# Feed-forward matmuls in another order: token tiles, or output halves, taken in turn

## The edit

In gate/up chunks 2 to 10 of each layer, the two token tiles of a piece become one step, `mm_both`, in which tile 0 and tile 1 alternate matmul by matmul. It waits at its start for both tiles' inputs and, on a new chunk, for both banks. In a down piece of one token tile the two output halves alternate. The other calls of `mm` have one output and keep their order. The number of matmuls and their operands stay the same.

```diff
+    def mm_both(i, lhs, uses, start, stop, ready):
+
+        while lo_waiting and lo_waiting[0] <= i:
+            split_lo()
+        split_lo()
+        if freed[0]:
+            freed[0] -= 1
+            split_hi()
+        split_lo()
+        plan.append(("mm_both", i, lhs, uses, start, stop, ready))
+        release[i] = ("filled", uses[-1]) if stop else ("used", count.next("used"))
+        freed[0] += 1
...
             use = [gu_bank() for _ in range(TT)]
-            for t in range(TT):
-                gate_up(c, t, 0, use[t], t == TT - 1)
+            mm_both(at[("gu", c, 0)], ("act", 0), use, True, False, [turned[t, 0] for t in range(TT)])
             if c > 2:
                 for t in range(TT):
                     turn_hid(c - 1, t)
+            mm_both(at[("gu", c, 1)], ("act", 4), use, False, True, [turned[t, 1] for t in range(TT)])
             for t in range(TT):
-                gate_up(c, t, 1, use[t], t == TT - 1)
+                hid[c, t] = use[t]
+                plan.append(("hidden", c, t, use[t], count.next("hid")))
...
-                    for o, (use, c0, width, start, stop) in enumerate(outs):
-                        for k in range(nk):
-                            xh = hi[lhs][:, k0 + k, t * P:(t + 1) * P]
-                            xl = lo[lhs][:, k0 + k, t * P:(t + 1) * P]
-                            for p, (a, w) in enumerate(((xh, wh), (xh, wl), (xl, wh))):
+                    for k in range(nk):
+                        xh = hi[lhs][:, k0 + k, t * P:(t + 1) * P]
+                        xl = lo[lhs][:, k0 + k, t * P:(t + 1) * P]
+                        for p, (a, w) in enumerate(((xh, wh), (xh, wl), (xl, wh))):
+                            for use, c0, width, start, stop in outs:
                                 ins = pe.matmul(bank[use[0]][:, 0:width], a, w[:, k, c0:c0 + width],
                                                 start=start and k == 0 and p == 0,
                                                 stop=stop and k == nk - 1 and p == 2)
-                        if use in full:
-                            ins.then_inc(filled[use[0]], 1)
+                                if use in full and k == nk - 1 and p == 2:
+                                    ins.then_inc(filled[use[0]], 1)
...
+                elif kind == "mm_both":
+                    _, i, (lhs, k0), uses, start, stop, ready = step
+                    _, nk, cols = pieces[i]
+                    for lb, ln in ready:
+                        pe.wait_ge(drained[lb], ln)
+                    pe.wait_ge(lo_done, i + 1)
...
+                    if start:
+                        for use in uses:
+                            take(use)
+                    for k in range(nk):
+                        for p, (x_part, w) in enumerate(((hi, wh), (hi, wl), (lo, wh))):
+                            for t, (b, n) in enumerate(uses):
+                                ins = pe.matmul(bank[b][:, 0:cols], x_part[lhs][:, k0 + k, t * P:(t + 1) * P],
+                                                w[:, k, :], start=start and k == 0 and p == 0,
+                                                stop=stop and k == nk - 1 and p == 2)
+                                if stop and k == nk - 1 and p == 2:
+                                    ins.then_inc(filled[b], 1)
+                    if not stop:
+                        ins.then_inc(piece_used, 1)
```

More of the change, by code:

```diff
@@ L1018, in _ @@
                                                 stop=stop and k == nk - 1 and p == 2)
-                        if use in full:
-                            ins.then_inc(filled[use[0]], 1)
+                                if use in full and k == nk - 1 and p == 2:
+                                    ins.then_inc(filled[use[0]], 1)
                     if frees:
+                        ins.then_inc(piece_used, 1)
[5 more added lines that the diff above has]
+                    pe.wait_ge(lo_done, i + 1)
+                    wh = weights(w_hi, i, HI_SLOTS).rearrange("p (k n) -> p k n", k=nk)
+                    wl = weights(w_lo, i, HI_SLOTS).rearrange("p (k n) -> p k n", k=nk)
+                    if start:
[10 more added lines that the diff above has]
+                    if not stop:
                         ins.then_inc(piece_used, 1)
```

## The program it belongs to

```python
def _swiglu(x, w_gate, w_up, w_down):
    hid = jax.nn.silu(jnp.einsum('bsd,df->bsf', x, w_gate)) * jnp.einsum('bsd,df->bsf', x, w_up)
    return jnp.einsum('bsf,fd->bsd', hid, w_down)

def reference(x, ...):
    x = _layer_norm(x, ln_in_g, ln_in_b)
    for l in range(DEPTH):            # DEPTH = 2
        mix = _mixer(x, w_in[l], b_f[l], w_pa[l], w_pb[l], w_pc[l], w_o[l])
        x = _layer_norm(DN_ALPHA * x + mix, ln1_g[l], ln1_b[l])
        ffn = _swiglu(x, w_gate[l], w_up[l], w_down[l])      # D_FF = 2816
        x = _layer_norm(DN_ALPHA * x + ffn, ln2_g[l], ln2_b[l])
    return x
```

## Where the time went without the edit

| | |
|---|---|
| time, median of 3 | 906.3 us |
| lowest, highest | 905.82, 906.94 us |
| span of the profiled execution | 905.5 us |
| TensorE matmul busy | 869.5 us, 96% |
| VectorE busy | 534.9 us, 59% |
| ScalarE busy | 396.6 us, 44% |
| share of the chain that ended last: TensorE, VectorE | 85%, 7% |
| granted TensorE clock in the feed-forward stretch 330 to 380 us | 1.00 |

### One profiled run, no edit

How to read it: one execution, slowest core, us unless ns; L and a number is a source line. 1 busy time by engine, 2 the same in 40 slices (tenths; PEclk the granted TensorE clock), 3 DMA queues, 4 the chain that set the end, 5 groups by cost and what they waited for, 6 DMA issues and landing times.

```text
span 905.5 us, 10788 instructions
## 1 busy us (share of the span) xinstructions
PE 869.5 (96%) x4148; PEld 711.6 (79%) x4148; DVE 534.9 (59%) x814; ACT 396.6 (44%) x541; POOL 52.0 (6%) x100
## 2 busy tenths in 40 slices
PE   2999999999998999999999999999999899999995
PEld 1887787788887888888878788877888788888884
DVE  6575564646787545445685656555658855445436
ACT  3463445545434434444337444554543454344330
POOL 0011142000000000000000213300000000000000
PEclk9999999999999999999999999999999999999998
DMA  8572424256544855565436342333664575665601
GB/s 305 171 266 82 140 74 137 93 186 223 183 150 170 274 188 184 188 194 176 152 106 232 118 139 82 128 117 117 209 232 140 175 247 189 211 196 161 215 1 47
DMA packets 93314, 149.34 MB, mean 165 GB/s; under 512 B 3408, under 2 KB 52688, under 8 KB 93264
## 3 DMA queue, kind: packets, MB, share of 16 engines
q1 hardware_dynamic: 93264, 148.65, 50.2%
HBM read 147.59 MB, written 1.05 MB: 164 GB/s over the span
## 4 chain that ended last, share of the span: by engine, by line
PE 85%; DVE 7%; ACT 3%; DMA 2%; issue 2%; POOL 1%; SPq 0%; DVEq 0%; POOLq 0%
PE bank L1016 74%; PE bank L1079 4%; DVE w_lo L827 3%; PE bank L1031 2%; DMA raw<-in_w_in 2%; PE bank L1101 2%; ACT w_hi L745 1%; PE bank L1091 1%; PE bank L1041 1%; DVE stats L950 1%; DVE x L983 1%; DVE x L947 1%; DVE x L980 1%; DVE act_lo L832 0%; PE bank L1059 0%
## 5 line engine op out<-in xcount | busy, mean ns | idle before, releaser
L827 DVE TENSOR_TENSOR w_lo<-raw,w_hi 128x2048 fp32r<-128x2048 f32 (+3 forms) x142 | 307.4, 2168 | 93.6 <-ACT w_hi L745 93.3
L1016 PE MATMUL bank<-w_hi,act_hi 128*128 128x512 f32 (+2 forms) x864 | 343.0, 397 | 3.4 <-DVE act_lo L832 3.4
L1016 PE MATMUL bank<-w_hi,act_lo 128*128 128x512 f32 (+2 forms) x864 | 332.9, 385 | 0.0
L1016 PE MATMUL bank<-w_lo,act_hi 128*128 128x512 f32 (+2 forms) x864 | 332.2, 384 | 0.0
L745 ACT CAST w_hi<-raw 128x2048 fp32r<-128x2048 f32 (+3 forms) x142 | 257.1, 1812 | 131.6 <-PE bank L1016 102.1
L1016 PEld LDWEIGHTS bank<-w_hi,act_hi 128*128 128x128 f32 x864 | 162.8, 188 | 38.5 <-DVE act_lo L832 3.8
L1016 PEld LDWEIGHTS bank<-w_hi,act_lo 128*128 128x128 f32 x864 | 162.7, 188 | 33.0
L1016 PEld LDWEIGHTS bank<-w_lo,act_hi 128*128 128x128 f32 x864 | 163.2, 189 | 28.6
L1016 PE MATMUL bank<-w_hi,y_hi 128*128 128x512 f32 x240 | 95.2, 396 | 0.0
L1016 PE MATMUL bank<-w_hi,y_lo 128*128 128x512 f32 x240 | 93.6, 390 | 0.0
L1016 PE MATMUL bank<-w_lo,y_hi 128*128 128x512 f32 x240 | 93.5, 389 | 0.0
(11 more groups left out here) (86 smaller groups left out, 548.8 us busy)
## 6 DMA issues: line engine op xcount, KB each, us to landing
raw<-in_w_in SPq DMA_DIRECT2D x48, 1024.0 KB, 5.1
raw<-in_w_gate SPq DMA_DIRECT2D x44, 512.0 KB, 3.9
raw<-in_w_up SPq DMA_DIRECT2D x44, 512.0 KB, 4.9
raw<-in_w_down SPq DMA_DIRECT2D x22, 1024.0 KB, 4.9
raw<-in_w_o SPq DMA_DIRECT2D x8, 1024.0 KB, 5.0
raw<-in_w_in SPq DMA_DIRECT2D x4, 768.0 KB, 4.4
raw<-in_w_pa SPq DMA_DIRECT2D x4, 768.0 KB, 4.4
raw<-in_w_pc SPq DMA_DIRECT2D x4, 768.0 KB, 4.4
```

The costliest lines, as they stand in the source:

```text
L827: dve.tensor_tensor(weights(w_lo, i, HI_SLOTS), weights(raw, i, RAW_SLOTS), weights(w_hi, i, HI_SLOTS).bitcast(F32), ALU.subtract).then_in ...
L1016: ins = pe.matmul(bank[use[0]][:, 0:width], a, w[:, k, c0:c0 + width], start=start and k == 0 and p == 0, stop=stop and k == nk - 1 and p ...
```

## Measured

Change in run time: +0.57%.

The changed kernel takes 911.3 us (median of 4 runs, 910.72 to 911.81) against 906.06 us for the kernel before beside it (905.54 to 906.94): ratio 1.0057, 95% interval 1.0042 to 1.0071, so 3.8 to 6.4 us slower. The profiled execution spans 909.3 us, at a mean granted clock of 0.997.

A forecast was written before the change was run, and what follows sets the result against it. TensorE was taken to bound the feed-forward stretches, its matmuls starting 0.22 to 0.23 us apart without waits. Losses of 2.4 + 1.15 + 1.15 = 4.7 us gave 911.0 us, 908.0 to 913.5 us in 8 of 10 cases.

The forecast's parts named there:

- No gain from different banks: Feed-forward matmuls: neighbours adding into different banks start 0.22 to 0.23 us apart, as in the same bank; nothing counted.
- Its rival: All 1,392 reordered matmuls: switching banks saves 0.0135 us each, 19 us, giving 892 us; chance of over 0.2% faster 0.13.
- Both banks undrained between chunks 9 and 10: Last two gate/up chunks: both drains stand after the last matmul, about 1.2 us idle TensorE per layer, 2.4 us.
- Both halves of the last down piece full at once, at the end: Kernel's end: two VectorE add-and-measure halves of 1.4 us stand after the last matmul, about 1.15 us later.
- The same in layer 0, for the first token's norm: Layer 0's last down piece: the same delay falls on the first token's norm, already waited for 1.6 us; another 1.15 us.

## Review

### Why the prediction was right, and where its steps were off

The measured outcome is 5.2 us slower (906.06 to 911.3 us), and its main cause is this: with the token tiles, or the output halves, taken in turn, both PSUM banks fill at the same time. At two places in each layer (between the last two gate/up chunks, 9 and 10, and at the last down piece) the work that frees or reads the first bank had been hidden under the matmuls that followed, and now it stands bare. With the old order put back at these two places alone, and 1,248 of the 1,392 matmuls still alternating, the kernel took 906.26 us against 906.25 for the kernel before; with only the 144 matmuls at those places alternating it took 911.63 us.

- **No gain from different banks.** The prediction read from the last down piece that a matmul into the other bank comes 0.22 to 0.23 us after its neighbour, as one into the same bank does, and counted nothing for the switching. Right: a gate/up chunk in the middle of the feed-forward takes 16.81 us in both orders. Its rival, that switching saves 13.5 ns at each matmul and brings the kernel to 892 us, is out: the kernel with 1,248 alternating matmuls and no loss elsewhere lies within 0.8 us of the kernel before, at most 0.7 ns for each.
- **Both banks undrained between chunks 9 and 10.** No down pass lies between these two chunks, so TensorE waits for the drain (Silu and multiply) of both banks; the prediction put 1.2 us for each layer on it. The mechanism was right; the size was 1.42 and 1.41 us by the distance between the transposes in the two chunks (11.37 to 12.79 and 12.78 us). The start was 1.29 us late, and the sum had no term for the matmuls behind it: the following pair came 0.54 us on instead of 0.45. With only the second piece of chunk 9 and the first of chunk 10 back in the old order the kernel took 908.58 us, and the distance was 11.37 us.
- **Both halves of the last down piece full at once, at the end.** The prediction said that VectorE's add and statistics of the first half would lose their cover and put 1.15 us on it; measured about 1.1 (20.56 to 21.65 us from the last feed-forward transpose to the end). Two adds with statistics of about 1.4 us now stand behind the last matmul, where one stood. With the last down piece of each layer alone back in the old order the stretch was 20.50 us and the kernel took 909.16 us.
- **The same in layer 0, for the first token's norm.** This is the step that failed in its reading: the prediction took a wait of 1.6 us in 425 to 470 us for the first token's norm and added 1.15 us to it. That wait ends at 468.08 us and belongs to the second token's norm, and it is 1.6 us after the change as well. For the first token's norm the kernel before had no wait. Its timeline (DVE is VectorE, PE L1031 the transposes):

```profile
453.45 0.75 DVE L983 SCALAR_TENSOR_TENSOR x<-x,rstd,shared 128x512 f32<-128x512 f32 x1
...
454.19 0.39 PE L1016 MATMUL bank<-w_hi,y_lo 128*128 128x512 f32 x1
...
454.42 0.60 PE L1031 MATMUL bank<-tables,x 128*128 128x128 f32 x4
...
457.40 0.39 PE L1016 MATMUL bank<-w_hi,y_lo 128*128 128x512 f32 x1
...
459.49 0.68 DVE L947 SCALAR_TENSOR_TENSOR x<-x,bank 128x512 f32<-128x512 f32 x1
...
468.08 0.66 PE L1031 MATMUL bank<-tables,x 128*128 128x128 f32 x4 [1.64 <-DVE x L983]
```

VectorE finished the half of x that is needed at 454.20, and the transposes began at 454.42, in step behind the matmul at 454.19. So the delay of the norm, about 1.1 us, first used up this margin of 0.2 us, and 0.92 us came through (8.41 to 9.33 us), 0.8 of it listed as a new wait. Had the margin been as wide as the delay, the wrong reading would have cost the term; that it was narrow is luck. The second token's norm did not move although its halves too now fill together: VectorE begins to add only at 459.49, 2.1 us after the last matmul (457.40), since it is busy with other work until then, and in the changed kernel it begins 2.1 us after the last matmuls as well (460.95 against 458.86).
- **The sum.** Forecast 4.7 us, in the traces 4.84 at the places and 4.75 from the first feed-forward transpose to the end; the timed difference is 5.2 us with an interval of 3.8 to 6.4. The chunk boundaries came out larger (2.83 instead of 2.4 us) and the layer 0 norm smaller (0.92 instead of 1.15). The two errors partly cancel, so the sum is closer than its terms.

TensorE: Matmul & The Clock Gate of the Trainium skill, section Back-to-back issue gap, gives 216 ns for an isolated matmul of 512 columns at full clock, and about 131 ns each for a sustained stream of weight loads and matmuls, which is what this kernel runs. The trace shows 227 ns, at a granted clock of 1.00 and in both orders, so here the measurement decides, and the difference is not a matter of which bank is written. What it is was not tried.

### What to carry to other kernels

When accumulation groups are interleaved, they finish together. Before doing it, look for each place where the group that used to finish first fed something, a drained buffer or a norm, while the second ran, and price what now stands bare; where another 24 matmuls (5.4 us) followed, the drain of about 1.2 us (both Silus and both multiplies, 869.16 to 870.33) stayed hidden and the interleaving was free. A wait listed for a window must be placed in time by its row before it is given to an event: the transposes for two norms 14 us apart share one line here, and TensorE waited for only one of them.

### What the runs showed of the hardware

Back-to-back 128x512 fp32r matmuls start 0.227 us apart (at a granted clock of 1.00) whether neighbours add into the same bank or into different ones, and whether the same moving weights are streamed twice in a row or not. After an idle gap of 1.13 us at a granted clock of 1.00, TensorE's first pair took 0.54 us from start to start instead of 0.45. The idle time is not needed for it: behind four transposes, with no gap before them, the first pair of the changed kernel took 0.55 us too:

```profile
354.88 0.60 PE L1066 MATMUL bank<-tables,act_fn 128*128 128x128 f32 x4
355.23 0.71 PE L1051 MATMUL bank<-w_hi,act_hi 128*128 128x512 f32 x2
355.78 0.63 PE L1051 MATMUL bank<-w_lo,act_hi 128*128 128x512 f32 x2
356.25 0.62 PE L1051 MATMUL bank<-w_hi,act_lo 128*128 128x512 f32 x2
```

What makes the first pair slow was not tried. A chunk boundary therefore costs more than the gap that the profile lists (1.41 against 1.13 us): the listed gap begins only when the modelled end of the last matmul has passed, and the slower first matmuls come on top.
